# One mixed block after another on one core: where the fourth tile's two norms stand, and the order of the first projection of block two

**Profiler page.** How to read it: one execution, slowest core, us unless ns; L and a number is a source line. 1 busy time by engine, 2 the same in 40 slices (tenths; PEclk the granted TensorE clock), 3 DMA queues, 4 the chain that set the end, 5 groups by cost and what they waited for, 6 DMA issues and landing times.

```text
span 2423.7 us, 27214 instructions
## 1 busy us (share of the span) xinstructions
PE 2246.2 (93%) x11009; PEld 1924.5 (79%) x11009; DVE 1520.3 (63%) x2301; ACT 986.9 (41%) x1434; POOL 628.0 (26%) x343
## 2 busy tenths in 40 slices
PE   6999998999778999998999999999989767999998
PEld 5756887889678999997988888888768556888887
DVE  3574344899877889883666768888742744332233
ACT  3453333333233799893332323323343434222222
POOL 1000002335655344541233334454020012000000
PEclk9999999999889999998999999999989768999999
DMA  3102233226566799997778889999422102232322
GB/s 146 53 18 74 89 123 110 87 83 213 180 198 195 259 362 340 345 344 282 250 270 304 287 301 382 380 383 382 174 83 93 47 9 78 87 105 87 105 90 85
DMA packets 128413, 453.35 MB, mean 187 GB/s; under 512 B 9504, under 2 KB 58784, under 8 KB 99616
## 3 DMA queue, kind: packets, MB, share of 16 engines
q1 hardware_dynamic: 31536, 225.46, 26.2%
q0 software_dynamic: 36864, 134.23, 15.5%
q10 hardware_dynamic: 59888, 91.92, 10.5%
HBM read 406.22 MB, written 45.35 MB: 186 GB/s over the span
## 4 chain that ended last, share of the span: by engine, by line
PE 71%; DVE 13%; ACT 8%; DMA 5%; issue 2%; POOL 1%; ACTq 0%; DVEq 0%
PE bank L426 22%; PE bank L427 22%; PE bank L428 22%; ACT hot_w L1157 2%; ACT staged L1172 2%; DMA row_squared<-in_u_experts,row_i 2%; DVE low L1430 2%; ACT high L918 2%; DVE hot L1781 1%; PE bank L578 1%; PE bank L446 1%; DVE top_i L1642 1%; PE bank L836 1%; DVE key_score L1644 1%; DVE top_i L1648 1%
## 5 line engine op out<-in xcount | busy, mean ns | idle before, releaser
L1430 DVE TENSOR_TENSOR low<-raw,high 128x2048 fp32r<-128x2048 f32 x177 | 406.0, 2297 | 527.2 <-ACT high L918 525.8
L426 PE MATMUL bank<-xt_high,high 128*128 128x384 f32 (+1 forms) x1736 | 639.6, 368 | 25.5 <-ACT hidden L1112 12.0
L427 PE MATMUL bank<-xt_low,high 128*128 128x384 f32 (+1 forms) x1736 | 625.6, 360 | 0.0
L428 PE MATMUL bank<-xt_high,low 128*128 128x384 f32 (+1 forms) x1736 | 625.2, 360 | 0.0
L918 ACT ACTIVATE high<-raw 128x2048 fp32r<-128x2048 f32 x211 | 400.6, 1910 | 248.2 <-DMA raw<-in_weights 144.0
L426 PEld LDWEIGHTS bank<-xt_high,high 128*128 128x128 f32 x1736 | 330.7, 190 | 66.5 <-issue 38.2
L428 PEld LDWEIGHTS bank<-xt_high,low 128*128 128x128 f32 x1736 | 329.9, 190 | 28.6
L427 PEld LDWEIGHTS bank<-xt_low,high 128*128 128x128 f32 x1736 | 330.6, 190 | 27.1 <-issue 0.2
L426 PE MATMUL bank<-high,weight_high 128*128 128x512 f32 x768 | 300.8, 392 | 0.3 <-DVE weight_low L1822 0.3
L427 PE MATMUL bank<-low,weight_high 128*128 128x512 f32 x768 | 299.1, 389 | 0.0
L428 PE MATMUL bank<-high,weight_low 128*128 128x512 f32 x768 | 299.0, 389 | 0.0
(11 more groups left out here) (256 smaller groups left out, 3230.3 us busy)
## 6 DMA issues: line engine op xcount, KB each, us to landing
raw<-in_weights SPq DMA_DIRECT2D x83, 1024.0 KB, 4.9
raw<-in_u_tiles SPq DMA_DIRECT2D x64, 1024.0 KB, 6.5
raw<-in_v_experts SPq DMA_DIRECT2D x64, 1024.0 KB, 6.8
expert_gates<-staged ACTq DMA_DIRECT2D x12, 2048.0 KB, 11.2
gate_in<-expert_gates ACTq DMA_DIRECT2D x32, 768.0 KB, 10.7
spilled_hidden<-hidden ACTq DMA_DIRECT2D x23, 768.0 KB, 8.0
hidden<-spilled_hidden ACTq DMA_DIRECT2D x23, 768.0 KB, 10.6
resid<-in_x SPq DMA_DIRECT2D x4, 512.0 KB, 6.4
```

Of the source, the lines that this page charges most:

```text
L426: T.matmul(o, l[0], r[0], start=first, stop=False)
L427: T.matmul(o, l[0], r[1], start=False, stop=False)
L428: return T.matmul(o, l[1], r[0], start=False, stop=last)
L1430: V.tensor_tensor(low_items[n % RING][:, :], raw_items[n % RING][:, :], high_items[n % RING][:, :].bitcast(F32), ALU.subtract).then_inc(*u ...
```

**Old kernel.**

| | us |
|---|---|
| three timed runs | 2418.55, 2423.39, 2421.62 |
| the profiled execution: its time, its span | 2425.41, 2423.7 |
| TensorE busy | 2246.2 (93%) |
| VectorE busy | 1520.3 (63%) |
| ScalarE busy | 986.9 (41%) |
| GpSimd busy | 628.0 (26%) |

**Computes.**

```python
# end of block one: experts chosen per token, then a residual and a norm
h = h + peer(rmsnorm(h, ln_ffn_g), w_query, sub_keys, u_experts, v_experts)   # 16384 experts, 8 heads x 16 chosen
x = rmsnorm(h, ln_final_g)                                                    # the "end" norm, eps 1e-5
# start of block two
h = rms_norm(x, pre_mix_norm)                                                 # the "pre" norm, eps 1e-6
proj = h @ w_in                                                               # 1024 x 2560
q, k, v_a, u, v_s = split(proj, 5 parts of 512)
```

**Modification.** The fourth tile's end norm and first pre norm steps are put behind group 30 (`NORM_FIRST`), its scaling, gain and split into the last group of values. On TensorE its transposes stand between the values of the second and third tile of the last group. On VectorE the fourth tile's gain stands before the additions of the value banks. The first projection goes tile by tile in the order 3, 0, 1, 2, each tile's transposes directly before its products, with both weight items held. One item's split is moved into the last group, the copy of the fourth tile's projection on ScalarE is moved forward, the norm buffers and the row `g_final` get other addresses, and four more of the sparse rows are used in the hot stage (88 instead of 84). The diff, with the address changes cut:

```diff
--- before.py
+++ after.py
@@ -44,7 +44,7 @@
 ROWS_OF_TILE = 2 * PAIRS
 NEAR = 4
-ROWS_CHOSEN, ROWS_HOT, ROWS_GROUP = 8, 84, 5
+ROWS_CHOSEN, ROWS_HOT, ROWS_GROUP = 8, 88, 5
 ROWS_EARLY = ROWS_CHOSEN * DENSE + ROWS_HOT
 HEADS2, W2 = 8, 512
@@ -389,7 +390,7 @@
         ffn_norm = Norm("ffn", lambda n: resid[:, n, :], D, EPS1, "g_ffn", 0, lambda n: ("mixed", n, 1), usual_buffers,
                         after=(("merged_low", CHUNKS - 1),))
         end_norm = Norm("end", lambda n: resid[:, n, :], D, EPS1, None, 0, lambda n: ("peered", n), final_buffers,
-                        on_scalar=True, after=(("weight_low", GROUPS - 1),))
+                        on_scalar=True)
         pre_norm = Norm("pre", lambda n: resid[:, n, :], D, EPS2, "g_pre_mix", 0, lambda n: ("ended", n),
                         final_buffers)
         gate_norm = Norm("gate", lambda n: u_gate[:, n, :], W2, EPS2, "g_out", 4, lambda n: ("gated", 7),
@@ -402,6 +403,9 @@
         ff_norm = Norm("ff", lambda n: resid[:, n, :], D, EPS2, "g_pre_ffn", 0, lambda n: ("mixed2", n), usual_buffers)
         out_norm = Norm("out", lambda n: down[:, n, :], D, EPS2, None, 0, lambda n: ("down_made", 1, n, 1), usual_buffers,
                         on_scalar=True)
+
+        NORM_FIRST = GROUPS - 2
+        AFTER_VALUES = (DENSE, *range(DENSE))
         pair_norms = [(gate_norm, k) for k in range(TILES)] + [(attn_norm, k) for k in range(TILES)]
@@ -435,12 +439,12 @@
             def wait_item(n):
                 pe.wait_ge(*at("item_low", n))
-            def turn_norm(norm, tile):
+            def turn_norm(norm, tile, ring="all"):
                 s = norm.normed[tile % 2]
                 pe.wait_ge(*at("normed", norm.tag, tile))
                 pe.wait_ge(*at("small_in"))
                 for half in range(norm.width // 512):
-                    bank = claim("all", ("turned", norm.tag, tile, half), ("gained", norm.tag, tile, half))
+                    bank = claim(ring, ("turned", norm.tag, tile, half), ("gained", norm.tag, tile, half))
                     for c in range(4):
                         f = (half * 4 + c) * P
                         done = T.transpose(bank[:, c * P:(c + 1) * P], s[:, f:f + P], ident)
@@ -767,6 +771,8 @@
             for n, v in pair:
                 wait_item(n)
             for tile in range(DENSE):
+                if tile == DENSE - 1:
+                    turn_norm(pre_norm, DENSE, "hidden")
                 for half in range(2):
                     for e, (n, v) in enumerate(pair):
                         done = add_values(k, e, v, tile, half)
@@ -777,16 +783,22 @@
-            for step in turns(6, TILES, 2):
-                for k, tile in step:
-                    if k == 4:
-                        turn_norm(pre_norm, tile)
-            ready = pre_norm.done(TILES - 1)
-
             def by_tile_ready(norm):
                 return lambda c, tile: norm.done(tile)
-            token_major(("qk", 0), xt, 2, by_tile_ready(pre_norm), lambda tile: ("qk_made", 0, tile))
+            held = [take() for _ in range(2)]
+            for tile in AFTER_VALUES:
+                if tile != DENSE:
+                    turn_norm(pre_norm, tile)
+                bank = claim("all", ("qk", 0, tile), ("qk_made", 0, tile))
+                pe.wait_ge(*at(*pre_norm.done(tile)))
+                for kk, (n, w) in enumerate(held):
+                    wait_item(n)
+                    done = products(bank, kk, [4, 4], xt, tile, w, 2)
+                    if tile == AFTER_VALUES[-1] and kk == 0:
+                        done.then_inc(*up("items_used", "item_used", n))
+                done.then_inc(*up("banks_filled", "qk", 0, tile))
+            mark("banks_filled", "item_used", held[-1][0])
             token_major(("qk", 1), xt, 2, by_tile_ready(pre_norm), lambda tile: ("qk_made", 1, tile))
             token_major(("v2",), xt, 2, by_tile_ready(pre_norm), lambda tile: ("v2_made", tile))
             for which in range(2):
@@ -934,7 +946,10 @@
             def norm_scale(norm, tile, before=None):
                 norm_root(norm, tile)
                 act.wait_ge(*at("inverse", norm.tag, tile))
-                if tile >= 2:
+                if norm is pre_norm and tile < DENSE:
+                    if tile:
+                        act.wait_ge(*at("turned", norm.tag, DENSE if tile == 1 else 0, 1))
+                elif norm is not pre_norm and tile >= 2:
                     act.wait_ge(*at("turned", norm.tag, tile - 2, norm.width // 512 - 1))
                 elif before:
                     act.wait_ge(*at("turned", before, TILES - 2 + tile, norm.width // 512 - 1))
@@ -1219,15 +1234,15 @@
                     if k == 5:
                         norm_high(pre_norm, tile)
-            between = turns(6, TILES, 2)
+            between = turns(6, DENSE, 2)
             for k, g in enumerate(ORDER):
                 weigh_high(k + 1)
                 if k == gelu_group:
                     act.wait_ge(*at("rows_used", PAIRS - 1))
                     A.activation(row_act[:, :], row_act[:, :], ACT.Gelu).then_inc(*up("row_gelu", "row_gelu"))
                 if k == GROUPS - 1:
-                    act.wait_ge(*at("weight_low", k))
-                    A.dma_start(g_final[:, :], g_final_src).then_inc(*up("g_final_in", "g_final_in", by=16))
+                    split_next()
+                    between_step([(3, DENSE), (5, DENSE)])
                     for step in between[:4]:
                         between_step(step)
                 else:
@@ -1246,9 +1261,18 @@
                         visit[then] = EARLY + k
                         for j in range(J):
                             expert_gelu(then, j)
-            for step in between[4:]:
+                if k == NORM_FIRST:
+                    act.wait_ge(*at("rows_used", ROWS_OF_TILE - 1))
+                    A.dma_start(g_final[:, :], g_final_src).then_inc(*up("g_final_in", "g_final_in", by=16))
+                    between_step([(0, DENSE), (1, DENSE)])
+            def copy_qk(which, tile):
+                A.activation(qk[:, which, tile, :], filled("qk", which, tile), ACT.Copy).then_inc(
+                    *up("qk_made", "qk_made", which, tile))
+
+            for n, step in enumerate(between[4:]):
                 between_step(step)
-            split_next()
+                if n == 2:
+                    copy_qk(0, DENSE)
             split_next()
@@ -1265,9 +1289,8 @@
             for which in range(2):
                 split_next()
                 split_next()
-                for tile in range(TILES):
-                    A.activation(qk[:, which, tile, :], filled("qk", which, tile), ACT.Copy).then_inc(
-                        *up("qk_made", "qk_made", which, tile))
+                for tile in range(TILES if which else DENSE):
+                    copy_qk(which, tile)
             split_next()
             split_next()
             for tile in range(TILES):
@@ -1861,8 +1884,14 @@
                             if j % 2 == 1:
                                 split_next()
                 take_rows(rows_by_group(k))
-            assert rows[0] == ROWS_OF_TILE
-            mark("rows_used", "peered", DENSE)
+                if k == NORM_FIRST - 1:
+                    assert rows[0] == ROWS_OF_TILE
+                    mark("rows_used", "peered", DENSE)
+                if k == NORM_FIRST:
+                    between_step([(0, DENSE), (1, DENSE), (2, DENSE)])
+                if k == GROUPS - 1:
+                    split_next()
+                    between_step([(3, DENSE), (4, DENSE)])
             for tile in range(DENSE):
                 for half_ in range(2):
                     r = resid[:, tile, half_ * 512:(half_ + 1) * 512]
@@ -2211,7 +2239,8 @@
                 if k + AHEAD < GROUPS and ORDER[k + AHEAD] >= EARLY:
                     split_next()
                     split_next()
-            for step in turns(6, TILES, 2):
+            norm_low(pre_norm, DENSE)
+            for step in turns(6, DENSE, 2):
                 for k, tile in step:
                     if k == 5:
                         norm_low(pre_norm, tile)
```

More of the change, by code:

```diff
@@ L245, in build @@
         usual_buffers = norm_buffers("tile", NORM_AT)
-        final_buffers = norm_buffers("final", 4096)
+        final_buffers = ([place(f"final_normed_{n}", at_, [D])[:, :] for n, at_ in enumerate((59392, 71680))],
+                         [place(f"final_squared_{n}", 67584 + n * 2048, [D // 2]).bitcast(BF16)[:, :] for n in range(2)])
         qt = place("qt", 0, [CHUNKS, SEQ])
@@ L317, in build @@
         g_rows, g_rows_src = row_place("g_ffn_row", "g_ffn", "g_ffn", 61440)
-        g_final, g_final_src = row_place("g_final_row", "g_final", "g_final", 0)
+        g_final, g_final_src = row_place("g_final_row", "g_final", "g_final", 55296)
         ln_rows, ln_rows_src = row_place("ln_rows", "ln_gain", "ln_bias", 12288)
```

**Estimate beforehand.** Around the seam TensorE's stream of products was taken to set the end. The kernel before at 2421.6 us, plus 6.5 at the seam and 3 for the rows in the hot stage, gave 2431 us, range 2419 to 2443.

**Outcome.** Run time went up by 0.99%.

The changed kernel takes 2444.98 us (median of six runs, 2443.20 to 2450.98), against 2422.61 us before (six runs, 2418.55 to 2427.16): 22.4 us more, a ratio of 1.0099 with a 95% interval of 1.0085 to 1.0112. The profiled execution took 2450.97 us, with a span of 2449.2.

What follows compares the result with a forecast made beforehand.

Steps and rivals of the forecast that it cites:

- 6.5 us for the seam: From the last value products to the projection's end: TensorE would end about 1803 instead of 1796.2, 6 to 7 us later.
- 3 for the hot stage: Hot stage, VectorE busy 89% and ScalarE 91%: four more sparse rows were taken to cost 3 us, an estimate.
- the price of a tile's products: First projection on TensorE: a tile's products were taken at 5.8 us, from 23.3 for four in the kernel before.
- 5.4 us from a tile's transposes to its products: First projection: from a tile's transposes to the end of its split, 5.4 us, paid before each of three tiles.
- 2 us in all for the lower clock: First projection: more stretches at the lower clock were to move its end from 1801 to about 1803.
- The wait for the last value bank: VectorE adds the last bank near 1761.5, behind the fourth tile's gain; TensorE stands from 1754.7 until then.
- The four more rows in the hot stage: Four more sparse rows were to cost 3 us in the hot stage, an estimate.
- The forecast's reason that nothing would come back: The groups that lose the four rows have TensorE as their limit, so the 3 us stay.
- The way to the other side: Seam: banks added early, fourth tile's products right behind the values, transposes overlapped; saves up to 8 us, about 2414; faster 0.14.
- a hole: TensorE's gap of about 19 us between the value products and the projection, which the fourth tile was to fill.

**Why the prediction was right in its direction and wrong in its size.**

The forecast was 2431 us (2419 to 2443), slower by over 0.2% with a chance of 0.62. Measured were 2445 us. The direction was right, but the loss was forecast at 9.4 us and was 22.4, outside the range. The sum had 6.5 us for the seam, the stretch from the last group of values to the projections of block two, and 3 for the hot stage; in the traces the seam lost 19.7, and in the timed runs the rows lost 7.

**The main cause: TensorE stops between tiles and then works at its lower clock.** The change puts each tile's transposes directly before that tile's products. The gain on VectorE, the rounding on ScalarE and the low part on GpSimd lie between the two, and TensorE has nothing else to do. It stood 4.4, 4.4 and 3.7 us, and after each stop it began its products at 1.2 GHz: the three tiles' products took 8.2, 8.2 and 7.1 us, and those of the first tile, behind a wait of 6.7 us for a bank, 8.1. All four had taken 23.1 us before. With the transposes moved one tile ahead and nothing else changed, the kernel took 2430.3 us, 14.7 us less; the three stops were gone, a tile took 5.6 us, and the seam was 21.2 us shorter. This is the largest single part of the loss, and the run shows it.

**The step of the prediction that failed: the price of a tile's products.** The forecast knew of the stops: it had 5.4 us from a tile's transposes to its products, and measured were 5.5, 5.5 and 4.7. But it took 5.8 us for a tile's products, from a trace in which the four followed each other without a stop, and allowed 2 us in all for the lower clock, which makes 25.2 us. They took 31.6, which is 6.4 us above that. The kernel before showed the sign: behind its own stops of 3.8 to 3.9 us eight transposes took 1.97 us in place of 1.07. The Trainium skill, page "TensorE: Matmul & The Clock Gate", section "HAM oscillation — how this bites in real kernels", describes a loop whose TensorE waits between bursts of matmuls and begins every burst at the lower clock. This trace agrees: behind each of these stops one product followed another after 0.43 us, later after 0.23.

**The term that was missing: the wait before the second projection.** There TensorE stood 4.6 us, and its first twelve products behind that took 5.1 us in place of 2.7; the sum had nothing for it. These 7.0 us and the 6.4 above account for the 13.2 by which the seam exceeded the forecast. The second projection claims the PSUM bank of tile 0's first projection, which ScalarE copies out only 14.4 us after the last tile's rounding, behind roundings of weight items and the sines of the positions. In the loop by tiles that rounding comes only 10.4 us before TensorE's last product ends; before the change it came at the start of the 23.1 us of products. With the copies of tiles 0 and 1 moved ahead of the roundings this stop vanished and the seam was 6.9 us shorter; the kernel took 2441.7 us, 3.2 us less, a difference within the noise of its four runs, and in the traces the stage behind took 3.4 us more. The forecast followed the banks into the first projection and stopped there.

**The wait for the last value bank was right.** The forecast had VectorE's additions held back by the fourth tile's gain, and TensorE standing for 6.8 us until the last one. The trace has 6.73 us, ended by that addition. With a bank of its own for the fourth tile the stop was gone and the seam 10.0 us shorter. The time fell by only 2.6 us, to 2442.4: 5.3 us were lost again in the attention stage behind. TensorE waits on its own account there and the moments at which its clock changes had moved; that this is the reason is not shown.

**The four more rows in the hot stage were under-sized.** The forecast took 3 us as an estimate; the kernel before with only these rows took 2430.4 beside 2423.3, 7 us more (4.6 to 9.7). The stage has VectorE at 89% and ScalarE at 91%, and the estimate treated it as one with room left. VectorE's waits for the gathers of the rows grew there from 23.7 to 29.2 us; how the loss divides between them and VectorE's own work is open. The forecast's reason that nothing would come back in the groups of values that lost the rows, for TensorE is their limit, agrees with the trace: the delay was 7.3 us ahead of them and 6.3 behind.

**The way to the other side was named, but this kernel does not take it.** It was said that the time could fall to about 2414 us if the fourth tile's products started right at the end of the values and the transposes overlapped better. As changed, neither happens. With 84 rows, the transposes one tile ahead and the copies moved together, the kernel took 2411.2 us, 12.5 less than before, although the wait of 6.8 us for the last addition was still there. So the new order as a whole can be worth its place once what surrounds it is mended. How much of that is the fourth tile's norms, and how much the order by tiles and the moved copies, no run separates.

The parts account for the whole: 9.7 us later at the last weights (7 from the rows, by the timed runs; kernels with the same 88 rows differ there by up to 6.9 us from one execution to another), 19.7 at the seam, 3.9 given back behind it, together 25.5 in the profiled executions. The medians differ by 22.4, and the profiled execution of the changed kernel, at 2450.97 us, is one of its two slowest. The 3.9 us were not explained.

**What to carry to other kernels.**

Work taken out of a hole pays only if the hole closes. When a stage is re-ordered by tiles, put each tile's transposes, or whatever starts a chain through the other engines, at least one tile's products ahead of their use. Where stops of some 4 us remain, look in the trace for what the work behind such stops already costs, and price the products by that; here each such stop cost its own length and up to 2.7 us more. Follow each PSUM bank to the engine that frees it, through the stage after the change too: work that this engine does in program order ahead of the copy may now start later and have less of TensorE's work beside it. A gain at one place should be looked for in the stages behind it as well.

**What was unexpected of the hardware.**

- Behind each stop of 3.7 to 4.4 us the products of a tile began at the lower granted clock (0.50), which came back 3 to 5 us into them, so that a tile took 7.1 to 8.2 us in place of 5.5. A stop of 1.2 us in the kernel before left the transposes behind it at full speed (1.07 us for eight).
- A saving ahead of a stage in which TensorE often waits need not arrive at the end. The stage from the first `v_gate` to the end took 537.4 to 542.7 us in eight kernels that do the same work in it, and kernels that were also alike at the seam agreed within 0.3 us (541.3 and 541.0, 537.4 and 537.5). So far as two pairs can show it, the difference goes with what happens at the seam and is not scatter. In one pair the clock stood at 0.50 in one and 0.65 in the other at the same distance from the stage's start; whether that is the cause was not tested.
